# A two-layer convolution trunk on eight cores: z chunks in slots between the output blocks of the last stage

### What is the reference?

```
h = concat([meta, x])                                  # (4, 16 + 8192, 1024)
hn = rmsnorm(h, norm_g[0])                             # layer 0: short gated convolution
bg, cg, xv, z = split(hn @ a_w_in)                     # 4 x 2048 channels
h = h + (silu(z) * bg * conv3(cg * xv)) @ a_w_out
hn = rmsnorm(h, norm_g[1])                             # layer 1: Conformer convolution
ua, ub, z = split(hn @ b_w_in)                         # 3 x 2048 channels
v = silu(layernorm(conv31(ua * sigmoid(ub))))          # layer norm over the 2048 channels
h = h + (silu(z) * v) @ b_w_out
out = rmsnorm(h, final_g)[:, 16:]
```

### Which lines change?

The main part is in the last stage. TensorE's z chunks of a tile no longer run as one group of sixteen between the output blocks of two tiles; from tile 1 on, four z chunks of the tile two ahead precede each output block, in tiles 1 to 5. The steps of the blocks on VectorE and ScalarE follow (every five steps), the ms of a block stands between gate and shift of the next step, and its norm behind that shift, one step earlier than before and ahead of the next residual add. GpSimd's queue issues the load of block n + 2 ahead of the store of block n. The last block is made in two column halves, and SP stores it.

Other parts: the gain of the first norm is loaded as one row and spread over the partitions by two matmuls with ones; the look-ahead ahead of the first projection is taken out on ScalarE and VectorE, and GpSimd issues `load_wa(1)` one block earlier; the first four `load_wab` go out at blocks 14, 18, 22 and 26 instead of 3 to 6; VectorE folds the four columns groups of each `ACC` into one, so that `ln_stats` has two matmuls.

```diff
+ZMIX = BLK2 * (NT2 - ZAHEAD)
 def post_at(k):
-    return 20 + 20 * (k // BLK2) + 2 * (k % BLK2)
+    if k < BLK2:
+        return [22, 24, 25, 27][k]
+    if k < BLK2 + ZMIX:
+        return 34 + 5 * (k - BLK2)
+    return NGT + 10 + k
...
             def ln_stats():
-                e.wait_ge(s_acc1, NQD)
-                e.wait_ge(s_acc2, NQD)
+                e.wait_ge(s_fold, 4)
                 for a in range(2):
-                    for gq in range(4):
-                        ins = e.matmul(bank[0:PH, a * QV:(a + 1) * QV], lhsT=MASKP[:], rhs=ACC[a][:, gq, :],
-                                       start=(gq == 0), stop=(gq == 3))
+                    ins = e.matmul(bank[0:PH, a * QV:(a + 1) * QV], lhsT=MASKP[:], rhs=ACC[a][:, 0, :], start=True, stop=True)
...
+                if n == BLK2 * NT2 - 1:
+                    for h in range(2):
+                        for j in range(JC):
+                            ins = e.matmul(pt[:, h * 512:(h + 1) * 512], lhsT=sz_slot(i, j)[:, b * 128:(b + 1) * 128],
+                                           rhs=WOB[:, j, h * 512:(h + 1) * 512], start=(j == 0), stop=(j == JC - 1))
+                        ins.then_inc(s_ph, 1)
+                    return
...
+            def spread_ga0():
+                e.wait_ge(s_one, 1)
+                e.wait_ge(d_ga[0], 16)
+                for h in range(2):
+                    ins = e.matmul(banks[6 + h], lhsT=ONES[0:1, :], rhs=GROW[0:1, h * 512:(h + 1) * 512], start=True, stop=True)
+                ins.then_inc(s_gb, 1)
...
             for i in range(NT2):
                 for b in range(BLK2):
+                    if i > 0 and i + ZAHEAD - 1 < NT2:
+                        for j in range(BLK2 * b, BLK2 * b + BLK2):
+                            zproj(i + ZAHEAD - 1, j)
                     out_b(i, b)
-                if i + ZAHEAD < NT2:
-                    for j in range(JC):
-                        zproj(i + ZAHEAD, j)
...
-            for k in range(-7, 0):
-                around(k)
+            square1(SLOT_BLK[-4])
+            for k in range(-3, 0):
+                square1(SLOT_BLK[k])
+                evac1(SLOT_BLK[k - 1])
+            evac1(SLOT_BLK[-1])
+            for k in range(3):
+                square1(SLOT_BLK[k])
...
-                k = (n - 27) // 20
-                m = n - 27 - 20 * k
-                if k >= 0 and k + ZAHEAD < NT2 and m < 14:
-                    for j in range(m + min(m, 2), m + 1 + min(m + 1, 2)):
-                        szb(k + ZAHEAD, j)
+                k, m = divmod(n - 30, 5)
+                if 0 <= k < ZMIX and m < BLK2:
+                    szb(ZAHEAD + k // BLK2, BLK2 * (k % BLK2) + m)
...
+            def fold(a, n):
+                e.wait_ge(s_acc1 if a == 0 else s_acc2, NQD)
+                e.tensor_tensor(out=ACC[a][:, 0:2], in0=ACC[a][:, 0:2], in1=ACC[a][:, 2:4], op=ALU.add).then_inc(s_fold, 1)
+                e.wait_ge(s_fold, n + 1)
+                e.tensor_tensor(out=ACC[a][:, 0], in0=ACC[a][:, 0], in1=ACC[a][:, 1], op=ALU.add).then_inc(s_fold, 1)
...
-            e.wait_ge(d_ga[0], 16)
-            for k in range(-6, 0):
-                around(k)
+            e.wait_ge(s_gb, 1)
+            e.tensor_copy(out=GA0[:], in_=Dp[3][:]).then_inc(s_ga0, 1)
+            for k in range(-4, 1):
+                ms(BLKS[SLOT_BLK[k]][1], SLOT_BLK[k], 0)
+                norm1(SLOT_BLK[k])
+            ms(BLKS[SLOT_BLK[1]][1], SLOT_BLK[1], 0)
...
                 if n >= GLAG:
                     gate_b(n - GLAG)
+                if n - 1 in POST_STEP:
+                    ms(128, POST_STEP[n - 1], 2 * NBLK)
                 if n < NGT:
                     shift_b(n)
+                if n - 1 in POST_STEP:
+                    norm3(POST_STEP[n - 1])
                 if n in POST_STEP:
                     resid_b(POST_STEP[n])
-                if n - 1 in POST_STEP:
-                    ms(128, POST_STEP[n - 1], 2 * NBLK)
-                if n - 2 in POST_STEP:
-                    norm3(POST_STEP[n - 2])
...
+            resid_half(last, 0)
+            resid_half(last, 1)
+            ms_last(last)
+            norm_half(last, 0)
+            norm_half(last, 1)
...
-            for k in range(-6, -2):
+            for k in range(-6, -3):
                 around(k)
             load_wa(1)
-            for k in range(-2, 0):
+            for k in range(-3, 0):
                 around(k)
...
-                if 3 <= b < 7:
-                    load_wab(b - 3)
+                if b in (14, 18, 22, 26):
+                    load_wab((b - 14) // 4)
...
                 rsqrt(128, n, 2 * NBLK)
-                store_out(n)
                 if n >= 1 and n + 2 < BLK2 * NT2:
                     load_h(n + 2)
+                if n + 1 < BLK2 * NT2:
+                    store_out(n)
...
+            e.dma_start(out=GROW[0:1, :], in_=gam_d[0, 0:1, :]).then_inc(d_ga[0], 16)
             load_x(0)
             load_x(1)
-            e.dma_start(out=GA0[:], in_=gam_d[0]).then_inc(d_ga[0], 16)
```

More of the change, by code:

```diff
@@ L654, in norm1 @@
                 e.wait_ge(s_rs, b + 1)
+                if b == 0:
+                    e.wait_ge(s_ga0, 1)
                 if b >= 3:
@@ L794, in gate_b, with resid_half, ms_last, norm_half @@
                                 op=ALU.mult).then_inc(s_g2, 1)
+            def resid_half(n, h):
+                e.wait_ge(s_ph, h + 1)
+                if h == 0:
+                    e.wait_ge(d_h[n % 3], 16 * (n // 3 + 1))
+                c = slice(h * 512, (h + 1) * 512)
+                e.tensor_tensor(out=OB[n % 3][:, c], in0=OB[n % 3][:, c], in1=Dp[CPAIR[n % 2]][:, c], op=ALU.add).then_inc(s_oh, 1)
+            def ms_last(n):
+                e.wait_ge(s_ssq, 2 * NBLK + n + 2)
+                e.scalar_tensor_tensor(out=MS[:, n:n + 1], in0=SSQ[:, n:n + 1], scalar=0.0, in1=SSQ[:, n + 1:n + 2],
+                                       op0=ALU.add, op1=ALU.add).then_inc(s_fold, 1)
+                e.wait_ge(s_fold, 5)
+                e.tensor_scalar(out=MS[:, n:n + 1], in0=MS[:, n:n + 1], scalar1=1.0 / D, scalar2=RMS_EPS,
+                                op0=ALU.mult, op1=ALU.add).then_inc(s_ms, 1)
+            def norm_half(n, h):
+                e.wait_ge(s_rs, 2 * NBLK + n + 1)
+                c = slice(h * 512, (h + 1) * 512)
+                e.scalar_tensor_tensor(out=OB[n % 3][:, c], in0=OB[n % 3][:, c], scalar=RS[:, n:n + 1], in1=GFIN[:, c],
+                                       op0=ALU.mult, op1=ALU.mult).then_inc(s_os, 1)
             def resid_b(n):
@@ L854, in dve_program @@
                     add_sq(4 * (JC - 1) + g2 // 2)
+            fold(1, 0)
+            fold(0, 2)
             ln_finish()
@@ L874, in dve_program @@
                     ms(128, k, 2 * NBLK)
-                if post_at(k) + 2 >= last:
                     norm3(k)
+            last = BLK2 * NT2 - 1
+            resid_half(last, 0)
[3 more added lines that the diff above has]
+            norm_half(last, 1)
         def pool_program(e):
@@ L1135, in sp_program @@
                 load_cv(n)
+            n = BLK2 * NT2 - 1
+            for h in range(2):
+                e.wait_ge(s_os, n + 1 + h)
+                e.dma_start(out=out_pq[2 * (n // BLK2) + 1, 128:256, h * 512:(h + 1) * 512],
+                            in_=OB[n % 3][:, h * 512:(h + 1) * 512]).then_inc(d_last, 16)
+            e.wait_ge(d_last, 32)
         pe_program(nc.tensor)
```

24 lines of the change are left out of this document (21 added, 3 removed).

### Where does the old version spend its time?

One profiled execution on the slowest core, in us unless ns is written; L12 is line 12 of the kernel. 1 busy time (PEld: TensorE's weight loads), 2 busy tenths in 40 slices (PEclk: granted clock), 3 DMA queues, 4 the chain that ended last, 5 costly groups with the idle time before them and its releaser, 6 DMA issues.

```text
span 2215.2 us, 35539 instructions; the slowest of 8 cores (2199.3 to 2215.2 us)
## 1 busy us (share of the span) xinstructions
PE 2143.3 (97%) x11328; PEld 1086.2 (49%) x11328; DVE 1332.6 (60%) x1919; ACT 694.9 (31%) x1147; POOL 354.9 (16%) x436
## 2 busy tenths in 40 slices
PE   5999999999999999989999999999999999988998
PEld 3555454545454545434444555555555444433443
DVE  5876565666666666533334666666666378776774
ACT  5631111111111111122222333333333455443441
POOL 3410000000000000010000233333233201122212
PEclk9999999999999999999999999999999999999999
DMA  8705220203131201176662655555545545555544
GB/s 200 205 32 113 60 57 20 58 20 77 39 77 39 58 20 51 52 199 211 206 220 72 126 128 134 134 129 134 124 122 125 198 129 168 175 167 150 149 128 163
DMA packets 154984, 258.53 MB, mean 117 GB/s; under 512 B 11728, under 2 KB 114288, under 8 KB 152112
## 3 DMA queue, kind: packets, MB, share of 16 engines
q1 hardware_dynamic: 137472, 184.93, 28.3%
q0 software_dynamic: 17328, 71.31, 15.0%
HBM read 192.99 MB, written 88.24 MB: 127 GB/s over the span
## 4 chain that ended last, share of the span: by engine, by line
PE 86%; DMA 7%; DVE 3%; issue 2%; SPq 1%; ACT 1%; POOL 0%; DVEq 0%; ACTq 0%; POOLq 0%
PE D L324 39%; PE D L373 20%; PE D L343 9%; PE D L411 7%; PE D L437 6%; PE D L391 4%; DMA OB<-H2d 3%; DMA XS<-xin 2%; DMA GT<-Gd 1%; DVE OB L809 1%; SPq L1058 1%; PE D L356 1%; PE D L310 1%; DVE ACC L762 0%; POOL out L920 0%
## 5 line engine op out<-in xcount | busy, mean ns | idle before, releaser
L324 PE MATMUL D<-HN,WA 128*128 128x512 bf16 (+2 forms) x4608 | 898.9, 358 | 1.4 <-ACT HN L502 1.4
L324 PEld LDWEIGHTS D<-HN,WA 128*128 128x128 bf16 x4608 | 449.3, 98 | 439.3 <-issue 3.8
L373 PE MATMUL D<-HN,WAB 128*128 128x460 bf16 (+4 forms) x2304 | 466.7, 358 | 0.8 <-DVE U L729 0.8
L373 PEld LDWEIGHTS D<-HN,WAB 128*128 128x128 bf16 x2304 | 224.4, 97 | 204.6 <-issue 1.4
L411 PE MATMUL D<-HN,WZ 128*128 128x512 bf16 x1024 | 232.7, 389 | 25.6 <-ACT SZB L568 19.2
L343 PE MATMUL D<-WOA,GT 128*128 128x512 bf16 (+1 forms) x1056 | 235.5, 382 | 9.3 <-DMA GT<-Gd 9.3
L687 DVE SCALAR_TENSOR_TENSOR AA<-PC,PAR,AA 128x512 f32<-128x512 f32 (+2 forms) x288 | 200.4, 696 | 31.4 <-DVE AA L683 1.8
L678 DVE TENSOR_TENSOR PC<-D,XV 128x512 f32<-128x512 f32 (+2 forms) x144 | 91.5, 635 | 201.0 <-PE D L324 200.8
L929 POOL TENSOR_TENSOR ACC<-ACC,CVS 128x1024 f32<-128x1024 f32 x64 | 152.4, 2381 | 360.0 <-DVE CVS L753 349.0
L729 DVE SCALAR_TENSOR_TENSOR U<-SG,D 128x460 bf16<-128x460 f32 (+3 forms) x144 | 90.9, 632 | 192.3 <-PE D L373 184.9
L881 POOL TENSOR_TENSOR RS<-MS,CST 128x1 f32<-128x1 f32 (+1 forms) x98 | 108.5, 1107 | 576.1 <-DVE MS L649 576.0
(11 more groups left out here) (67 smaller groups left out, 1603.8 us busy)
## 6 DMA issues: line engine op xcount, KB each, us to landing
CVd<-CVS SPq DMA_DIRECT2D x64, 512.0 KB, 3.6
CVB<-CVd SPq DMA_DIRECT2D x128, 256.0 KB, 3.6
UR<-U SPq DMA_DIRECT2D x256, 64.5 KB
XS<-xin SPq DMA_DIRECT2D x32, 512.0 KB, 7.3
XR<-xin SPq DMA_DIRECT2D x32, 512.0 KB, 5.1
H2d<-H SPq DMA_DIRECT2D x32, 512.0 KB, 6.1
OB<-H2d POOLq DMA_DIRECT2D x32, 512.0 KB, 6.3
out<-OB POOLq DMA_DIRECT2D x32, 512.0 KB, 3.4
```

What stands on the lines that cost most here:

```text
L324: ins = e.matmul(bank, lhsT=WA[j % 4][:, wi, kc, :], rhs=HN[:, kc, TOFF[t]:TOFF[t] + TLEN[t]], start=(kc == 0), stop=(kc == KC - 1))
L373: ins = e.matmul(bank, lhsT=WAB[j % 4][:, h, kc, :], rhs=b_view(j, t, HN[:, kc]), start=(kc == 0), stop=(kc == KC - 1))
```

### How fast was the old version?

| | us |
|---|---|
| median of three executions | 2208.21 |
| lowest, highest | 2206.94, 2221.32 |
| profiled execution | 2216.78 |
| its span on the slowest core (core 2) | 2215.2 |
| spans of the other cores | 2199.3 to 2208.0 |
| TensorE busy in the span of core 2 | 2143.3 (97%) |
| VectorE, ScalarE, GpSimd busy | 1332.6, 694.9, 354.9 |

### What was expected?

TensorE's work nearly fills the span, so only its idle places can be won. Slowest core 0: 2208.0 + 1.6 - 32.5 (z waits less first slot) - 2.5 (start) - 1.7 (tail) = 2172.9, said as 2173; range 2163 to 2190.

### Faster or slower?

New time over old: 0.9843, so faster.

The changed kernel takes 2176.05 us (median of six executions, two of which took 2531 and 2534 us and the other four 2174.79 to 2176.18) against 2208.18 for the kernel before on the same chip: ratio 0.9843, interval [0.9814, 0.9872], or 1.6% less. Predicted were 2173.0. The profiled execution took 2175.6 us.

The account below looks back on a forecast made before the run.

Parts of the forecast that it names:

- the slots: Last stage: four z chunks ahead of each output block let ScalarE empty the banks; 35.0 us won on core 0.
- The bound: Last stage: TensorE waits for SZB in five z tiles, as late residual loads hold up VectorE and ScalarE; 35.0 us on core 0.
- What cures it: Last stage: the new z order removes the five z waits, 32.5 us net on core 0; moved queues carry no charge.
- VectorE's pace: Last stage: VectorE needs 12.3 us per z-and-output-block pair against TensorE's 13.82, so it stays off the bound.
- Rival (a): Last stage: VectorE becomes the bound at 14.6 us a slot, twenty slots lose 15 us: 2188; chance 0.12.
- the block of 0.6 us: Last stage: VectorE and GpSimd excluding each other at the norm could add one shift, 0.6 us, to VectorE's slot.
- First slot: Output block (1,0), now 20.7 us earlier, waits about 2 us for tile 1's gates; 2.5 charged (0 to 6).
- Fold: Statistics: eight fp32 products become two; counted zero, bounds 2.7 us won to 2.4 lost.
- The restart: TensorE's resumption after the statistics: same time as before, arriving 2.7 us earlier and waiting longer than its 3.57 us.
- Start: Ahead of the first projection: earlier norm and smaller gain load win 2.5 us (0 to 4), first projection near 26 us.
- GT: Core 2's wait for the GT load goes as WAB loads move to blocks 14 to 26: 11.8 us won there.
- Tail: Behind the last product: the last block in halves wins 1.7 us (1.0 to 2.5), leaving about 6.9.

Follow-up runs that it names:

- the slots alone: Kernel before with only the new z order (four z chunks ahead of each output block) and its block and SZB steps: 2184.84 to 2192.61 us, ratio 0.9903.
- the loaded run: Changed kernel with four unused 512-column multiplications added on VectorE behind the norm in each of nineteen slots: 2188.51 us at best, ratio 0.9905.

### Why the prediction came out as it did

The total held: 2173 against 2176.05, inside the range. In part that is luck. The sum went by core 0, and core 0's span came to 2169.3 us, or 2170.3 with the 1.0 us that the execution took beyond its longest span: 2.6 below the forecast. Core 2, for which 2168.6 had been worked out, came to 2174.2 in the same way, and core 7, for which no sum was made, set the time. And the largest term would have come true without the slots that it was credited to. By its steps:

- **The bound.** Right: the 35 us stood in the z waits behind late residual loads, and the restart-to-end stretch fell by 31.0 us on core 0, where 32.5 had been worked out.
- **What cures it.** Missed. The prediction credits the slots and prices them with 35.0, less 2.5 for the first slot, and it put the queue's new order at no charge and the norm's place at no gain. Any one of the three does most of it (24.8 to 31.5 of 33.4 us), and the slots alone do least. The prediction says that the load of block 3 has to follow the store of block 0; that store went out at 1829.67, and what stood right ahead of the load on the queue was the store of block 1:

```profile
1836.56 0.57 POOL L920 DMA_DIRECT2D out<-OB  x1 [3.38 <-DVE OB L809]
```

With the load moved ahead of the store, it went out 4.0 us behind the store of block 0 (core 7, 1823.82 to 1827.79) instead of 7.5. The place of the norm shows in the earlier trace rows: the norm at 1844.29 stands behind the add at 1843.15, and it is the norm of the block before, whose store stands ahead of the next load. I read that chain back to the queue, and not on to the place of the norm on VectorE.

- **VectorE's pace.** Right in size: 12.3 us a slot worked out, 12.3 by the loaded run, 12.5 in the changed kernel (13.81 less the 1.35 of waiting for TensorE); 0.2 and 0.53 us of waits where 0.3 and 0.6 were put. Rival (a) needed 14.6. The exclusion of VectorE and GpSimd in the Trainium skill (SBUF — State Buffer, "Who interferes with whom") fits most rows of the rsqrt: 0.91 us where VectorE then stands waiting for it, 2.07 where VectorE went on with two-input work. It doesn't fit all: on core 2 of the kernel before six of 32 took 0.87 us, among them the one at 1823.01, though VectorE went on in the same way. The norm's wait was 0.53 all the same, and the block of 0.6 us for which the prediction reckoned 12.9 did not come.
- **First slot.** Gate wait 1.8 us on every core, about 2 predicted; the clock behind it was not lost in the changed kernel (7.07 us for the next 32 matmuls), but it was in the run of the slots alone (9.47).
- **Fold.** Zero to 1.2 us; the wait at the restart took most of it, as argued.
- **The restart.** Mis-sized. It was held as on the kernel before, and on core 0 it gained 1.1; on core 7 it takes 2.4 us more. The sum went by core 0, and core 7, which had been 4.1 us ahead of it, ended 5.3 us behind it. Of the 9.4 us between their gains 3.5 are this term, 3.4 the start and 2.3 the last stage; so it is the largest single part, not the only one.
- **Start.** Mis-sized: 2.5 taken, 1.35 kept in the mean, 4.1 on core 0 and 0.7 on core 7, although the first projection came at 21.6 to 23.2 us where 26 was said. Against the spread of the other kernels with the same start (934.04 to 936.20, where the old start gives 935.05 to 935.84) what is kept can't be told from the named bound, zero. That WA1's earlier issue takes its part from the x blocks is not borne out: issued 12.7 us later it brought no earlier projection, and 7.6 us were lost.
- **GT and tail.** GT: 11.8 expected on core 2; its stretch from the first product of layer 0's output to the statistics fell by 10.0, and no core waits for GT. That the moved WAB loads did it is borne out by 13 kernels' traces, up to the gain's load, which changed with them. Tail: 1.7 expected, 2.0 measured.

What stays open is why the restart differs so much between cores and kernels (24 to 34 us), though with the statistics on GpSimd's queue its mean was 26.6 to 27.5 us in three kernels, and 28.1 to 30.4 in ten with them on SP's; and which of `UR`'s late loads go with what. No run varied these alone.

### What carries over to other kernels?

When one engine's queue makes another late, write down every edit that would break the chain, and don't credit the largest: three reorderings each freed the same engine here, and the cheapest, which moves one line, won most in the last stage. A head start is worth what the next data allow, so price it where the stages meet, not at its first instruction. And take the sum for every core: the one that loses least from the old cause can become the slowest through a round trip that the sum held as fixed.

### What did the runs show of the hardware?

The same GpSimd instruction on 128 x 1 took 0.56 us with VectorE idle, 0.91 where VectorE soon stood waiting for it, and mostly 2.07, at times 0.87, where VectorE went on. A small store issued 6.0 us sooner, on another queue, brought the restart 2.4 us nearer to the statistics. A 1 MB load moved 12.7 us later, to 27.79 us, held TensorE for 5.5 to 9.3 us.
